# Second half of token tile 1 behind the last mixer product in two quarters of 256 channels

**Profile.** How to read it: one execution, slowest core, us unless ns; L and a number is a source line. 1 busy time by engine, 2 the same in 40 slices (tenths; PEclk the granted TensorE clock), 3 DMA queues, 4 the chain that set the end, 5 groups by cost and what they waited for, 6 DMA issues and landing times.

```text
span 1313.0 us, 21175 instructions
## 1 busy us (share of the span) xinstructions
PE 1257.9 (96%) x8567; PEld 714.7 (54%) x8567; DVE 574.1 (44%) x1109; ACT 291.5 (22%) x510; POOL 14.3 (1%) x38
## 2 busy tenths in 40 slices
PE   9999999999999999999999999999999999999997
PEld 8999889999983343333333333334333333344332
DVE  5898999987655232322232222223222222232231
ACT  5443444445451111110110011001100110011111
POOL 1000000000000000000000000000000000000000
PEclk9999999999999999999999999999999999999999
DMA  9543343446688999999999999999999999999995
GB/s 354 191 161 130 134 178 134 148 173 229 277 352 335 416 430 430 429 432 431 432 431 432 431 432 431 432 432 431 432 432 433 432 431 431 431 431 425 428 428 237
DMA packets 27712, 466.98 MB, mean 356 GB/s; under 512 B 4376, under 2 KB 4936, under 8 KB 6073
## 3 DMA queue, kind: packets, MB, share of 16 engines
q1 hardware_dynamic: 27673, 466.43, 85.2%
HBM read 465.37 MB, written 1.05 MB: 355 GB/s over the span
## 4 chain that ended last, share of the span: by engine, by line
PE 64%; DMA 33%; DVE 2%; issue 1%; ACT 0%; DVEq 0%; POOL 0%; SPq 0%; ACTq 0%; POOLq 0%
PE pb L602 17%; PE pb L847 17%; DMA work<-in_w_gate_up 9%; PE pb L874 9%; DMA work<-in_w_down 9%; DMA late_w<-in_w_gate_up 6%; DMA split_w<-in_w_down 4%; PE pb L904 2%; DMA split_w<-in_w_gate_up 2%; DMA late_w<-in_w_down 2%; PE pb L762 2%; PE pb L793 2%; PE pb L542 1%; PE pb L688 1%; PE pb L690 1%; PE pb L689 1%
## 5 line engine op out<-in xcount | busy, mean ns | idle before, releaser
L1684 DVE TENSOR_SCALAR work<-pb 64x512 f32<-64x512 f32 x64 | 43.7, 682 | 526.3 <-PE pb L854 525.2
L847 PE MATMUL pb<-work,ubuf 128*64 128x512 f32 x992 | 220.3, 597 | 19.8 <-DMA work<-in_w_gate_up 19.7
L602 PE MATMUL pb<-parts,whi 128*128 128x272 f32 (+1 forms) x1248 | 204.1, 285 | 0.0
L602 PEld LDWEIGHTS pb<-parts,whi 128*128 128x128 f32 x1248 | 172.4, 188 | 3.6 <-issue 3.6
L847 PEld LDWEIGHTS pb<-work,ubuf 128*64 128x64 f32 x992 | 74.6, 138 | 152.5 <-issue 152.3
L1236 DVE TENSOR_TENSOR wlo<-work,whi 128x1024 fp32r<-128x1024 f32 x104 | 126.7, 1224 | 33.0 <-ACT whi L1006 32.1
L847 PE MATMUL pb<-late_w,ubuf 128*64 128x512 f32 x576 | 127.2, 593 | 8.0 <-DMA late_w<-in_w_gate_up 8.0
L1006 ACT ACTIVATE whi<-work 128x1024 fp32r<-128x1024 f32 x104 | 109.9, 1061 | 110.0 <-PE pb L602 86.2
L874 PE MATMUL pb<-work,ubuf 128*64 128x512 f32 x576 | 131.2, 597 | 2.8 <-DMA work<-in_w_down 1.5
L602 PE MATMUL pb<-parts,wlo 128*128 128x272 f32 (+1 forms) x624 | 126.1, 284 | 0.0
L847 PE MATMUL pb<-split_w,ubuf 128*64 128x512 f32 x472 | 104.1, 593 | 10.0 <-DMA split_w<-in_w_gate_up 9.6
(11 more groups left out here) (255 smaller groups left out, 1258.7 us busy)
## 6 DMA issues: line engine op xcount, KB each, us to landing
work<-in_w_gate_up SPq DMA_DIRECT2D x28, 4096.0 KB, 30.8
split_w<-in_w_gate_up SPq DMA_DIRECT2D x14, 4096.0 KB, 30.8
late_w<-in_w_gate_up SPq DMA_DIRECT2D x13, 4096.0 KB, 30.8
work<-in_w_down SPq DMA_DIRECT2D x12, 4096.0 KB, 29.0
work<-in_w_in SPq DMA_DIRECT2D x39, 1024.0 KB, 4.8
late_w<-in_w_down SPq DMA_DIRECT2D x7, 4096.0 KB, 29.0
split_w<-in_w_down SPq DMA_DIRECT2D x7, 4096.0 KB, 29.0
work<-in_w_down SPq DMA_DIRECT2D x11, 2048.0 KB, 19.8
```

The lines of the kernel that those rows point to most:

```text
L602: ins = pe.matmul(pb[:, bank + j, 0:TALL - t0], w[:, x, k * UNIT + j * P:k * UNIT + (j + 1) * P], of, start=first and w is whi and of is x ...
L847: ins = pe.matmul(pb[u * SLOTS:(u + 1) * SLOTS, bank, :], xT[:, 2 * i + k, :], w[:, k, u * HID:(u + 1) * HID], start=(i == 0 and k == 0), ...
L1684: dve.tensor_scalar(hg, pb[0:SLOTS, 4 + s, :], LIMIT, None, ALU.min).then_inc(min_rdy, 1)
```

**Starting point.**

| | before |
|---|---|
| median time of 3 runs | 1314.86 us (1314.64 to 1314.94) |
| span of the profiled execution | 1313.0 us |
| mean granted TensorE clock | 0.998 |
| TensorE busy (products) | 1257.9 us, 96% |
| VectorE busy | 574.1 us, 44% |
| ScalarE busy | 291.5 us, 22% |
| memory reads | 465.37 MB, 355 GB/s over the span |
| chain that ended last | TensorE 64%, DMA 33%, VectorE 2% |

**Computes.**

```python
def token_mixer(h, ...):              # gated sum of a convolution branch and a retention branch
    ...
    merged = jax.nn.sigmoid(g_a) * y_conv + jax.nn.sigmoid(g_b) * y_ret
    return merged @ w_mix_out

def moe_ffn(xn, w_router, b_router, w_gate_up, b_gate_up, w_down, b_down):
    logits = (xt @ w_router + b_router).astype(jnp.float32)
    top_v, top_i = lax.top_k(logits, TOP_K)          # 4 of 32 experts
    gates = jax.nn.softmax(top_v, axis=-1)
    ...  # tokens sorted by expert, each expert's gated MLP, weighted sum back per token

def reference(x, ...):                # 256 tokens behind 16 meta tokens, D = 1024, float32
    ...
        h = h + token_mixer(rmsnorm(h, norm_mix_w[layer]), ...)
        h = h + moe_ffn(rmsnorm(h, norm_ffn_w[layer]), ...)
    out = rmsnorm(h, norm_final_w)
    return out[:, N_META:]
```

**Patch.** The third unit of tile 1 (n = 2) stays in bank 3, and the fourth (n = 3) goes to bank 1. The last 512 channels of tile 1, one step so far, become two steps of 256: the residual, two transposes each, the copy, the square and the router product. The first quarter's residual stands ahead of the first choice on VectorE, and its two transposes stand within the last mixer product, behind column k = 4. Behind the mixer the order on TensorE was: router (columns 0 to 3), four transposes, first half of the gather, router (4 to 7), second half of the gather. It is now: router (0 to 3), router (4 and 5), first half of the gather, two transposes, second half of the gather, router (6 and 7). The norm's sum has one more small step on VectorE, and the counts of the semaphores follow.

```diff
--- before.py
+++ after.py
@@ -291,6 +291,7 @@
 
         GATE0 = 2 * UC + 6 * HEADS
         RET0, CONV0 = GATE0 + 2 * UC, GATE0 + 3 * UC
+        LAST_Q = 1
         LRET, LCONV, LMIX = RET0, RET0 + 2 * UC, RET0 + 3 * UC
 
         def place(u):
@@ -531,7 +532,7 @@
             pool.memset(hu, 0.0).then_inc(clip_rdy, 1)
 
             for t in range(TT):
-                pool.wait_ge(sq_done, 7 + t)
+                pool.wait_ge(sq_done, 8 + t)
                 pool.tensor_scalar(stat[:, 3 + t:4 + t], stat[:, t:t + 1], 1.0 / D, EPS, ALU.mult, ALU.add).then_inc(vr_done, 1)
                 pool.wait_ge(vr_done, 6 + t)
                 rsqrt(stat[:, 6 + t:7 + t], stat[:, 3 + t:4 + t], 1).then_inc(pow_done, 1)
@@ -721,19 +722,19 @@
                     if c == 0:
                         ins.then_inc(m_used, 1)
 
-            def turn_h2(t, half):
-
-                pe.wait_ge(h2_done, 2 * t + half + 1)
-                for k in range(4 * half, 4 * half + 4):
-                    ins = copyT(pb[:, 4 + 2 * t + half, (k % 4) * P:(k % 4 + 1) * P], hx[:, t, k * P:(k + 1) * P], P)
+            def turn_h2(done, t, k0, k1):
+
+                pe.wait_ge(h2_done, done)
+                for k in range(k0, k1):
+                    ins = copyT(pb[:, 4 + 2 * t + k // 4, (k % 4) * P:(k % 4 + 1) * P], hx[:, t, k * P:(k + 1) * P], P)
                 ins.then_inc(x2t, 1)
 
-            def router(t, half):
-                pe.wait_ge(x2e, 2 * t + half + 1)
-                for k in range(4 * half, 4 * half + 4):
+            def router(done, t, k0, k1):
+                pe.wait_ge(x2e, done)
+                for k in range(k0, k1):
                     ins = pe.matmul(pb[:, 4 + 2 * t, 0:NE], xn2T[:, k, t * P:(t + 1) * P], wr[:, k, :],
                                     start=(k == 0), stop=(k == KC - 1))
-                if half:
+                if k1 == KC:
                     ins.then_inc(lgt, 1)
 
             def gather_first(t, bank, half):
@@ -759,23 +760,27 @@
                             pe.wait_ge(route, 1)
                             pe.matmul(pb[:, 0, 0:NE], before[:, :], mask[:, 0, :], start=True, stop=True,
                                       skip_group_check=True).then_inc(rank_done, 1)
-                        ins = pe.matmul(pb[:, 2 * t + n // 2, n % 2 * UNIT:(n % 2 + 1) * UNIT], yret[:, k, t * P:(t + 1) * P],
+                        bank = LAST_Q if t and n == 3 else 2 * t + n // 2
+                        ins = pe.matmul(pb[:, bank, n % 2 * UNIT:(n % 2 + 1) * UNIT], yret[:, k, t * P:(t + 1) * P],
                                         ring[:, s, k, :], start=(k == 0), stop=(k == KC - 1))
+                        if t and n == 3 and k == KC // 2:
+                            turn_h2(4, 1, 4, 6)
                     ins.then_inc(mix_done, 1)
                     if t and n == 1:
-                        turn_h2(0, 0)
-                        turn_h2(0, 1)
+                        turn_h2(1, 0, 0, 4)
+                        turn_h2(2, 0, 4, 8)
                     if t and n == 2:
-                        turn_h2(1, 0)
+                        turn_h2(3, 1, 0, 4)
                         pe.wait_ge(wr_rdy, 1)
-                        router(0, 0)
-                        router(0, 1)
-
-            router(1, 0)
-            turn_h2(1, 1)
+                        router(1, 0, 0, 4)
+                        router(2, 0, 4, 8)
+
+            router(3, 1, 0, 4)
+            router(4, 1, 4, 6)
             gather_first(0, 5, 0)
-            router(1, 1)
+            turn_h2(5, 1, 6, 8)
             gather_first(0, 5, 1).then_inc(first_done, 1)
+            router(5, 1, 6, 8)
             pe.matmul(pb[:, 1, 0:NE], ones[:, :], mask[:, 0, :], start=True, stop=False)
             keep_busy(3, 2)
             pe.wait_ge(route, 2)
@@ -1125,20 +1130,21 @@
             sc.wait_ge(h2_done, 2)
             sc.activation(junk2, hx[:, 0, :], ACT.Square, accum_out=stat[:, 0:1]).then_inc(sq_done, 1)
 
-            def evacuate(t, half):
-                sc.wait_ge(x2t, 2 * t + half + 1)
-                sc.activation(xn2T[:, 4 * half:4 * half + 4, t * P:(t + 1) * P],
-                              pb[:, 4 + 2 * t + half, :].rearrange("p (k n) -> p k n", n=P), ACT.Copy).then_inc(x2e, 1)
-
-            def square_half(half):
-                sc.wait_ge(h2_done, 3 + half)
-                sc.wait_ge(sq_done, 4 + half)
-                sc.activation(junk2[:, 512:1024], hx[:, 1, half * 512:(half + 1) * 512], ACT.Square,
-                              accum_out=stat[:, 2 - half:3 - half]).then_inc(sq_done, 1)
+            def evacuate(done, t, k0, k1):
+                sc.wait_ge(x2t, done)
+                sc.activation(xn2T[:, k0:k1, t * P:(t + 1) * P],
+                              pb[:, 4 + 2 * t + k0 // 4, k0 % 4 * P:(k0 % 4 + k1 - k0) * P].rearrange("p (k n) -> p k n", n=P),
+                              ACT.Copy).then_inc(x2e, 1)
+
+            def square_part(q, c0, c1, col):
+                sc.wait_ge(h2_done, 3 + q)
+                sc.wait_ge(sq_done, 4 + q)
+                sc.activation(junk2[:, c0:c1], hx[:, 1, c0:c1], ACT.Square,
+                              accum_out=stat[:, col:col + 1]).then_inc(sq_done, 1)
 
             def normalize(t):
                 sc.wait_ge(pow_done, 4 + t)
-                sc.wait_ge(h2_done, 2 * t + 2)
+                sc.wait_ge(h2_done, 5 if t else 2)
                 sc.activation(hw[:, t, :], hx[:, t, :], ACT.Copy, scale=stat[:, 6 + t:7 + t]).then_inc(xf_rdy, 1)
 
             def first_part(t):
@@ -1149,15 +1155,17 @@
                 sc.wait_ge(xr_rdy, 2 * t + 1)
                 sc.activation(x3[:, 1, t, :], of, ACT.Copy).then_inc(x3_rdy, 1)
 
-            evacuate(0, 0)
-            evacuate(0, 1)
-            square_half(0)
+            evacuate(1, 0, 0, 4)
+            evacuate(2, 0, 4, 8)
+            square_part(0, 0, 512, 2)
             normalize(0)
             first_part(0)
-            evacuate(1, 0)
+            evacuate(3, 1, 0, 4)
             second_part(0, rest)
-            square_half(1)
-            evacuate(1, 1)
+            square_part(1, 512, 768, 9)
+            evacuate(4, 1, 4, 6)
+            square_part(2, 768, 1024, 1)
+            evacuate(5, 1, 6, 8)
             normalize(1)
             first_part(1)
             for t in range(TT):
@@ -1205,7 +1213,7 @@
             for t in range(TT):
                 sc.wait_ge(acc_done, t + 1)
                 if t:
-                    sc.wait_ge(sq_done, 6 + t)
+                    sc.wait_ge(sq_done, 7 + t)
                 sc.activation(junk2, pb[:, 2 * t:2 * t + 2, :].rearrange("p a b -> p (a b)"), ACT.Square,
                               accum_out=stat[:, t:t + 1]).then_inc(sq_done, 1)
             sc.wait_ge(weighed, 1)
@@ -1506,11 +1514,11 @@
             dve.tensor_tensor(brows[2 * NE:3 * NE, :], brows[2 * NE:3 * NE, :], bias3[2 * NE:3 * NE, :],
                               ALU.subtract).then_inc(b3_step, 1)
 
-            def residual(t, half):
-
-                part = slice(half * 512, (half + 1) * 512)
-                dve.wait_ge(mix_done, 4 * t + 2 * half + 2)
-                dve.tensor_tensor(hx[:, t, part], hx[:, t, part], pb[:, 2 * t + half, :], ALU.add).then_inc(h2_done, 1)
+            def residual(done, t, bank, c0, c1):
+
+                dve.wait_ge(mix_done, done)
+                dve.tensor_tensor(hx[:, t, c0:c1], hx[:, t, c0:c1], pb[:, bank, c0 % 512:c0 % 512 + c1 - c0],
+                                  ALU.add).then_inc(h2_done, 1)
 
             def weigh_router():
 
@@ -1565,21 +1573,24 @@
             do(dve.tensor_copy(tabf[:, 0:NE], iota_b[:, 0:NE]))
             dve.wait_ge(rout_in, 32)
             weigh_router()
-            residual(0, 0)
-            residual(0, 1)
+            residual(2, 0, 0, 0, 512)
+            residual(4, 0, 1, 512, 1024)
             variance(0, P, 4)
-            residual(1, 0)
+            residual(6, 1, 2, 0, 512)
             dve.wait_ge(sq_done, 5)
             dve.tensor_scalar(stat[:, 14:15], stat[:, 2:3], 1.0 / D, EPS, ALU.mult, ALU.add).then_inc(half_done, 1)
             rest_of(0, rest, 1)
+            residual(7, 1, 3, 512, 768)
             choose(0)
             third_part(0, rest, 2)
             settle(0)
             shift(0)
-            residual(1, 1)
-            dve.wait_ge(half_done, 1)
+            residual(8, 1, LAST_Q, 768, 1024)
             dve.wait_ge(sq_done, 6)
-            dve.tensor_scalar(stat[:, 4:5], stat[:, 1:2], 1.0 / D, stat[:, 14:15], ALU.mult, ALU.add).then_inc(vr_done, 1)
+            dve.tensor_scalar(stat[:, 15:16], stat[:, 9:10], 1.0 / D, stat[:, 14:15], ALU.mult, ALU.add).then_inc(half_done, 1)
+            dve.wait_ge(half_done, 2)
+            dve.wait_ge(sq_done, 7)
+            dve.tensor_scalar(stat[:, 4:5], stat[:, 1:2], 1.0 / D, stat[:, 15:16], ALU.mult, ALU.add).then_inc(vr_done, 1)
             choose(1)
             settle(1)
             shift(1)
@@ -1628,7 +1639,7 @@
```

(6 more changed lines are left out.)

**Effect.** About level: a run takes 0.14% more time than it did.

| | before | after |
|---|---|---|
| median of 21 runs each, us | 1315.52 (1314.64 to 1317.79) | 1317.65 (1316.31 to 1318.69) |
| ratio after / before | | 1.0014, 95% interval 1.0008 to 1.0019 |
| span of the profiled execution, us | 1313.0 | 1316.0 |
| mean granted TensorE clock, profiled execution | 0.998 | 0.995 |

What follows compares the result with a forecast made beforehand. TensorE's own order of work was taken as the bound. The moved half gather, 0.92 us, less a little for overlap, gave +0.85 us: 1314.86 + 0.85 = 1315.7 us, range 1314.6 to 1316.6.

Steps and rivals of the forecast that it cites:

- TensorE's own order bounds the stage: From the last mixer product to the end of tile 1's router product TensorE never waits; that end sets what follows.
- half a gather ahead of the last router columns delays the choice of experts: Second half of the gather, 0.92 us, now precedes the router product's last quarter; with better overlap of quarters, +0.85 us.
- the early and late transposes cancel: Two transposes move into the last mixer product: about 0.32 us later there, 0.32 us earlier behind it.
- the shorter steps of the quarters save nothing: Behind the mixer, the shorter late residual, copy and square only shorten waits that TensorE does not have.
- waits there for about 0.19 + 0.92 = 1.1 us: TensorE's wait during VectorE's choice of experts, no longer covered by the gather's second half: about 1.1 us.
- the delay stays to the end: The +0.85 us reaches the first expert's products and the refill of the weight buffers, and lasts to the kernel's end.
- the weight transfers do not swallow the delay: Denies the rival: transfers behind the first expert, late anyway, swallow the delay, giving 1314.8 us; no separate chance given.
- the order's term: Delay from putting the gather's second half, 0.92 us, before the last router quarter; +0.85 us after a little for overlap.

**Why the prediction missed.**

The kernel became slower by 0.14% (interval 0.08 to 0.19%; medians 1317.65 us against 1315.52), and the main cause is a pause of 1.07 us that the new order leaves TensorE ahead of the rank product: behind it TensorE's granted clock halves, and the second tile's gather takes 3.65 us instead of 1.97. With the pause filled by useless products and nothing else changed the gather took 1.97 us again and the kernel 1315.77 us, against 1315.74 for the kernel before beside it.

- That TensorE's own order bounds the stage, and that half a gather ahead of the last router columns delays the choice of experts: right. Moving that half gather alone, in the old kernel, delayed the choice by 0.84 us (4.08 us behind the mixer instead of 3.24). It cost 1.4 us of time (ratio 1.0012, interval 1.0003 to 1.0021), and that includes the price of the slow clock, which fell there too.
- That the early and late transposes cancel, and the shorter steps of the quarters save nothing: nearly right. With the quarters but the old order the choice came 0.43 us sooner behind the mixer (2.81 instead of 3.24), for 0.22 us given to the two transposes within the mixer product. The changed order is thus 3.70 - 3.24 + 0.22 = 0.68 us late, where 0.85 was forecast. This term was a little too large.
- That TensorE "waits there for about 0.19 + 0.92 = 1.1 us": the length was right (1.07 us), and this is the step that failed. The pause was entered only as lost time, already counted in the delay of the choice. It has a second price, the clock, which the prediction put at nothing without a word. The granted clock went from 1.00 to 0.50 (2.4 to 1.2 GHz), and from the choice to the last addition of gathered tokens the changed kernel took 6.66 us instead of 4.98: 1.68 us, two and a half times the delay by the order. Together 0.68 + 1.68 = 2.36 us at this stage, and 2.13 us between the medians.
- The Trainium skill, "TensorE: Matmul & The Clock Gate", Part 1 (the HAM clock gate), says that a hardware monitor lets through half or all of TensorE's clock pulses by how busy the engine has lately been. The trace agrees as far as it goes: 0.50 behind the pause, and 1.00 again after some 7 us. The three filler products that stand ahead of the rank product in the old kernel are what held the clock there: in a trace without them it fell to 0.50 too, and the kernel took 1316.49 us (ratio 1.0007, interval 0.9998 to 1.0016).
- That the delay stays to the end: right. From the last addition on, the next 55 us are the same to 0.02 us in the traces of both kernels and of the four variants; the weight transfers do not swallow the delay.
- Not all of the slow clock was paid for. The first expert product took 8.63 us instead of 7.09, but VectorE's chain of routing tables beside it was longer, and the 1.5 us vanish behind it.
- The range of 1314.6 to 1316.6 us stood on a base of 1314.86 us from three runs. Over 21 runs the kernel before has a median of 1315.52 and reaches 1317.79, so the base was 0.66 us low and the range too narrow for the scatter of either kernel. Of the 1.95 us between the forecast of 1315.7 and the 1317.65 measured, 0.66 is the base; the rest is the rise of 2.13 us where 0.85 was forecast.

What stays open: from the weight transfer 55 us behind the stage to the final store, single traces differ by up to 1.1 us (861.45 to 862.53) without following the change. This scatter is as large as the order's term, which is why the 0.68 us are shown by traces and not by the times. Why the clock fell earlier in one kernel and later in another at similar pauses was not tried. Nor was it tried why other pauses, some of them longer, left it at 1.00: in the kernel before, TensorE waits for weights for 1.8 to 2.0 us nineteen times between 617 and 1172 us, and the clock fell behind one of these waits, near 706 us.

**What to carry to other kernels.**

When a change opens a pause on TensorE, price it twice: the time waited, and, should the clock fall, the work behind it at half the clock, as far as that work lies on the chain. Whether it falls cannot be told from the length of the pause in these traces; look at the granted clock of the stretches behind it. Products that compute nothing may be holding the clock; before reordering around them, ask whether they still cover the wait. A step that is split so that its parts overlap better is only worth what the last part's place in the program order allows: here the split alone saved 0.2 us in the trace, and with the order that came with it the stage lost 2.36.

**What the runs showed of the hardware.**

- In each of the three kernels with a pause of 0.85 to 1.07 us of weight loads (0.74 to 0.89 of products) ahead of the rank product, the granted clock fell from 1.00 to 0.50 behind it, after hundreds of microseconds at 1.00. In each of the three with a pause of 0.19 us there it stayed at 1.00. A shorter pause ahead of the gather, 0.38 us, stands in all of them but the old kernel with half a gather moved ahead, so it does not tell them apart. That is one trace of each kernel.
- The length of a pause does not decide it alone. In the kernel before, TensorE pauses 1.24 us at 412.32 us and the clock stays at 1.00, and of its nineteen waits for weights of 1.8 to 2.0 us only one, ending at 705.33, has a fall behind it:

```profile
412.32 0.43 PE L866 MATMUL pb<-ident,work 64*128 64x64 f32 x2 [1.24 <-DVE ubuf L1625]
```

```profile
412.00:414.00 2.00, 1.68 (x13) 0.96 (x15) 0.84 (x4) 0.38 (x1) 0.00 (x0) 1.00 1.03 442
705.00:707.00 2.00, 1.67 (x6) 0.77 (x8) 0.00 (x0) 0.00 (x0) 0.00 (x0) 0.71 1.03 442
```

- The fall is not at the pause but up to some 2 us behind it: in the changed kernel from about 391 us, with the pause over at 390.25; in the old kernel without filler only within the gather that began at 391.24. What runs in the slow spell therefore varies, and with it the price: 1.68 and 0.66 us.
- The mean clock of a whole execution hints at such a spell and does not place it. Its median is 0.993 to 0.994 over the runs of the three kernels with the pause, and 0.995 to 0.997 over those of the three without. But the traced runs of the changed kernel and of the one with the pause filled both have 0.995: the second has no fall at this stage and two others, near 1058 and 1174 us. Only the clock by stretch tells them apart.
